# Masking a product instead of a matrix, and splitting one subtraction over two engines, in a chunked delta rule

## The chip, the cores and the metric

One Trainium2 chip; the program runs on its 8 cores, each of which computes 64 of the 512 positions. There is no exchange between the cores: a core computes the parts of the recurrent scan that its positions need from the other chunks by itself. The metric is the device time of the slowest core in microseconds (us). Engines are named as in the profile: PE is TensorE (PEld its weight loads), DVE is VectorE, ACT is ScalarE, POOL is GpSimd, SP is SyncE, whose queue issues the DMAs. Lines (L1034) are lines of the kernel before.

## The reference, cut to what matters

The layer has three token mixers side by side (windowed attention, a gated DeltaNet in both directions, cross-attention to 256 memory tokens), merged through sigmoid gates, and then a convolutional gated MLP. All is float32.

```
L   = where(strict, (k*beta) @ k.T * decay, 0);  A = L + I           # per chunk of 64, per head
sol = triangular_solve(A, [v*beta, k*beta*exp(gc)])                  # unit diagonal
v_new = u - w @ S;  o = q_in @ S + qk @ v_new;  S = S*exp(gl) + k_up.T @ v_new
merged = g_attn*(y_attn @ w_br_attn) + g_dn*(y_dn @ w_br_dn) + g_mem*(y_mem @ w_br_mem)
x = x + merged @ w_out;   x = x + (silu(a) * b) @ w_down,   [a|b] = conv3(rmsnorm(x) @ w_up) + bias
```

The change touches the triangular solve and the gates of `merged`.

## The kernel before, in words

**Slots.** Each core treats its own chunk and the seven others as five slots. Slots 1 to 4 hold two other chunks each, one on the lower and one on the upper 64 partitions, and give the matrices by which the state passes through a chunk. Slot 0 is the core's own chunk in both directions. Every tile of a slot has 128 partitions and 8 heads of 64 columns, 128x512.

**The inverse in six levels.** For every slot the inverse of A is built by doubling. The strict part is in tile `nn`. At level l a mask (`pair_mask(l)`) keeps the entries that join two neighbouring blocks of 2^l rows. Tile `yx` holds the inverse so far, as X (`yx[:, b, 1]`) and transposed as Y (`yx[:, b, 0]`). A level has two stages:

- `levw(s, l)`: W = masked `nn` times X. POOL makes the masked matrix (`nm`, two buffers by l % 2, L2220) and says `nm_made`; PE multiplies (L1034); ACT copies the bank to `wx` (L1642).
- `levy(s, l)`: X's product and Y's product with W in two banks (L1048, L1052), and DVE subtracts both from `yx` (L2019, L2022). The last level makes one product only.

Level 0 has no W: PE turns the masked matrix itself (L1022, L1026) and DVE subtracts it from the identity (L2008, L2009).

**Ahead of the levels** stand `decs` and `dec`: POOL builds an operand (L2201, `b_made`), PE sums it (L992), ACT takes the exponential (L1639), POOL masks it (L2206, L2207), PE multiplies keys by keys (L1011) and DVE forms `nn` (L2002). **Behind them** stand `uw` (L1068) and `mn` (L1096). For `uw` and `mn` POOL makes two scaled key tiles (L2226, L2227) and a scaled identity, which it writes over `nn` (L2232), and DVE forms the slot's matrix `MN` from it (L2033, L2034). Then the chunks are chained (`chain`, L1111, DVE L2049), scanned (`scanv`, `scans`), and normalised.

**The order.** One list, `ORDER`, is walked by every engine: each engine's program is the list with the stages in which it has a part. An engine therefore works strictly in list order, and a wait of one instruction holds all behind it. The list is made by `walk_order`. Five lanes of slots, 1, 2, 3, 4, 0, run staggered by `LANE_APART = 8` stages of 15, so that the end of one slot alternates with the beginning of the next; where two stages meet, the older slot's goes first:

```
levy(s,3) decs(t) | levw(s,4) dec(t) | levy(s,4) levw(t,0) | levw(s,5) levw(t,1) | levy(s,5) levy(t,1) | ...
```

**The fill.** Between the stages of the lanes stands independent work for PE, dealt out in proportion to weights (`WEIGHTS`): products with streamed weights (`mkv`, `gate`, `by`, `up`, one "unit" of 512 KB at a time, L881, L885 and L961), and the small steps of attention and of the memory branch. The `gate` products make the three gates, the `by` products the branches times their output weights; ACT makes tanh of a gate (L1499) in tile `tg`, DVE multiplies it with the branch (L1782). In the list of before, the first half of gate 1 stands with the attention; then come `by` 0, the second half of gate 1, `by` 1 and gate 2. `tg` has room for one gate, so ACT's tanh of gate 1 waits until DVE has used gate 0.

**Banks.** PSUM has four banks for streamed products (`G_N`) and four for the small ones (`D_N`), each given out in rotation. PE counts finished fills up in two semaphores, `g_full` and `d_full`, and a reader waits for the number of its fill; readers count up `g_free` and `d_free` of a bank when they have emptied it, and PE waits for those before it fills the bank again.

**Weights.** SP loads units in list order into a ring of buffers that grows as tiles of earlier stages come free (L766), and waits for PE to have used the unit that had the buffer. The weights of `mkv` are split in two parts by ACT (L1402) and DVE (L1700).

Of the kernel before, what the change touches and what calls it, by code (L numbers as in the profile page):

```python
# [292 lines left out]
def walk_order():  # L293
# [17 lines left out]

    others = halves("gate", 0) + halves("gate", 1)[:8]
    attention = [("mkT",), ("aT",), ("mqT",)] + [("bias_keys", i) for i in range(4)] + [("mscore",), ("attn_s", 0), ("attn_m", 0), ("attn_e", 0), ("mscale",), ("attn_d", 0),
# [3 lines left out]
    by = halves("by", 0)  # L317
    fill += by[:4] + [("edge_q",)] + by[4:] + [("edge_m",)] + halves("gate", 1)[8:] + halves("by", 1) + halves("gate", 2)
    fill = flat(fill)
# [120 lines left out]
def encoder_layer(nc, W, out, stop=None):  # L440
# [7 lines left out]
    with ctx:  # L448
# [123 lines left out]
        osq = after("osq", [P, 4, T])  # L572
        tg = after("tg", [P, 2, RES_W])
        here = at_end[0]
# [60 lines left out]
        attn_max, attn_exp, attn_scaled, mem_max, mem_scaled = (signal(n) for n in ("attn_max", "attn_exp", "attn_scaled", "mem_max", "mem_scaled"))  # L635
        b_made, em_made, nm_made, kk_made, egl_made, state_made = (signal(n) for n in ("b_made", "em_made", "nm_made", "kk_made", "egl_made", "state_made"))
        edge_squared, edge_root, edge_product, edge_copied, edge_exp, edge_ready, beta_folded, squares_made, o_root = (signal(n) for n in (
# [44 lines left out]
        def of_nth(st):  # L682
            return NTH[st]

        def x_fill(s, l):
# [126 lines left out]
        def _(pe):  # L812
# [201 lines left out]
            def levw(s, l):  # L1014

                f, b = D_FIRST[st], buffer(s)
                if l == 0:
                    x_bank, y_bank = d_claim(f), d_claim(f + 1)
                    pe.wait_ge(nm_made, of_nth(st) + 1)
                    for g in range(2):  # L1020
                        moving = nm[half_rows[g], b, 0].rearrange("p h c -> p (h c)")
                        mm(y_bank[half_rows[1 - g], :], const("ident64", half_rows[g]), moving, start=True, stop=True)  # L1022
                        for h in range(4 * g, 4 * g + 4):
                            for hf in range(2):
                                r = half_rows[hf]
# [4 lines left out]
                pe.wait_ge(nm_made, of_nth(st) + 1)  # L1030
                evacuated(x_fill(s, l - 1))
                for h in range(DH):
                    for g in range(2):
                        last = mm(bank[half_rows[1 - g], h * CHUNK:(h + 1) * CHUNK], nm[half_rows[g], b, l % 2, h, :], yx[half_rows[g], b, 1, h, :], start=True, stop=True)  # L1034
                last.then_inc(d_full, 1)

            def levy(s, l):
# [3 lines left out]
                evacuated(D_FIRST[("levw", s, l)])  # L1041
                evacuated(y_fill(s, l - 1))
                for h in range(DH):
# [342 lines left out]
        def _(act):  # L1386
# [57 lines left out]
            def product_out(key):  # L1444
# [43 lines left out]
                elif kind == "gate":  # L1488

                    _, b = key  # L1490
                    if b == 2:

                        for fd in range(D_FIRST[("dec", 0)], D_FIRST[("dec", 0)] + 2):
                            act.wait_ge(d_free[fd % D_N], fd // D_N + 1)
                    if b == 1:

                        act.wait_ge(*g_freed(G_FIRST[("by", 0)]))
                    for src, dst in zip(wide_filled(fg), parts_of((tgd if b == 2 else tg)[:])):
                        ins = activation(dst, src, ACT.Tanh, scale=0.5)  # L1499
# [23 lines left out]
            for place_, st in enumerate(order):  # L1523
# [160 lines left out]
        def _(dve):  # L1684
# [79 lines left out]
            def product_out(key):  # L1764
# [13 lines left out]
                elif kind == "by":  # L1778
                    b = key[1]
                    g_evacuated(G_FIRST[("gate", b)])  # L1780
                    for src, t_, m_ in zip(wide_filled(fg), parts_of(tg[:]), parts_of(merged[:])):
                        ins = v.scalar_tensor_tensor(t_ if b else m_, t_, 1.0, src, ALU.add, ALU.mult)  # L1782
                    ins.then_inc(g_free[fg % G_N], 1)
                    if b:
                        g_evacuated(fg)
                        v.tensor_tensor(merged[:], merged[:], tg[:], ALU.add).then_inc(m_summed, 1)
                elif kind == "bd":
# [19 lines left out]
            for place_, st in enumerate(order):  # L1807
# [195 lines left out]
                elif kind == "levw":  # L2003
# [3 lines left out]
                    if l == 0:  # L2007
                        free(v.tensor_tensor(yx[:, b, 1], eye, heads(filled(f)[:, :]), ALU.subtract), f)  # L2008
                        free(v.tensor_tensor(yx[:, b, 0], eye, heads(filled(f + 1)[:, :]), ALU.subtract), f + 1)  # L2009
                    elif (s, l) == (0, LEVELS - 1):  # L2010
                        free(v.tensor_tensor(wx[:, b], eye, heads(filled(f)[:, :]), ALU.subtract), f)
                elif kind == "levy":
# [4 lines left out]
                    else:  # L2017
                        evacuated(x_fill(s, l - 1))
                        free(v.tensor_tensor(yx[:, b, 1], yx[:, b, 1], heads(filled(f)[:, :]), ALU.subtract), f)  # L2019
                        if l < LEVELS - 1:  # L2020
                            evacuated(y_fill(s, l - 1))
                            free(v.tensor_tensor(yx[:, b, 0], yx[:, b, 0], heads(filled(f + 1)[:, :]), ALU.subtract), f + 1)  # L2022
                elif kind == "uw":
# [3 lines left out]
                elif kind == "mn":  # L2027
                    s, b = a[0], buffer(a[0])
                    dve.wait_ge(egl_made, of_nth(st) + 1)
                    for h in range(2):  # L2030
                        bank = filled(f + h)[:, :].rearrange("p (i m c) -> p i m c", i=4, m=2)
                        dst = MN[:, 2 * (s - 1) + h]
                        v.tensor_tensor(dst[:, :, 0, :], nn[:, b, 4 * h:4 * h + 4, :], bank[:, :, 0, :], ALU.subtract)  # L2033
                        free(v.tensor_copy(dst[:, :, 1, :], bank[:, :, 1, :]), f + h)  # L2034
# [75 lines left out]
        def _(pool):  # L2110
# [23 lines left out]
            for place_, st in enumerate(order):  # L2134
# [68 lines left out]
                elif kind == "dec":  # L2203
# [4 lines left out]
                    if s == 0:  # L2208
                        link(ins)
                        ins = g_.tensor_tensor(dec[:, b, 0], dec[:, b, 0], wide(b_slot[:, s, :]), ALU.mult)  # L2210
                    say(ins, em_made)
                elif kind == "levw":
                    s, l = a
                    b = buffer(s)
                    if l == 0:
                        for fk in range(D_FIRST[("dec", s)], D_FIRST[("dec", s)] + 2):
                            pool.wait_ge(d_free[fk % D_N], fk // D_N + 1)
                    if l >= 2:
                        pool.wait_ge(d_full, D_FIRST[("levw", s, l - 2)] + (2 if l == 2 else 1))
                    say(g_.tensor_tensor(nm[:, b, l % 2], nn[:, b], eight(pair_mask(l)), ALU.mult), nm_made)  # L2220
                    if l == LEVELS - 1:
# [6 lines left out]
                        if s:  # L2228

                            eye = const("ident64").unsqueeze(1).to_broadcast([P, 4, CHUNK])  # L2230
                            for h in range(2):
                                ins = g_.tensor_tensor(nn[:, b, 4 * h:4 * h + 4, :], eye, wide(e_gl[:, s, h, :]), ALU.mult)  # L2232
                            say(ins, egl_made)
# [84 lines left out]
```

## Time and profile before

| | |
|---|---|
| median of 3 runs | 477.45 us (475.74 to 479.57) |
| the profiled execution | 478.04 us |
| its span on the slowest core (core 4) | 476.2 us |
| spans of all cores | 464.8 to 476.2 us |
| mean granted clock of PE on core 4 | 0.967 |
| busy on core 4: PE, DVE, ACT, POOL | 415.3, 211.2, 157.0, 105.6 us |
| mean rate of the DMA engines | 179 GB/s |

The profile shows one execution on its slowest core. Times start at the first instruction. A row of the timeline has the start, the time taken, engine, line, operation, the tile written and those read, the number of instructions merged into the row, and, in brackets, how long the engine had been idle before it and which engine and line ended that ("issue" is idle time for which the profile shows no releaser). PE's granted clock has two levels, 2.4 GHz (1.0) and 1.2 GHz (0.5).

### The profile page before, as it was taken

The page shows a single profiled execution, that of the slowest core. Times are in us where ns is not written, and L with a number is a line of the kernel's source. Part 1 is how long each engine was busy: PE and PEld are TensorE (multiplying, and loading weights), DVE is VectorE, ACT ScalarE, POOL GpSimd, SP SyncE. Part 2 cuts the span into 40 slices and gives each one's busy share as a digit, 9 for nine tenths or more (in the row PEclk, how much of TensorE's full clock was granted, in tenths as well). Part 3 has the DMA queues.
Part 4 walks back from the last instruction along what each step waited for, and adds up shares of the span by engine and source line. Part 5 has one row for each costly group of instructions (what it writes and reads, how often), then busy time and mean ns, then how long its engine had stood idle before and what let it go on. Part 6 is the DMA issues. An engine that isn't in the chain of part 4 may idle for free.

```text
span 476.2 us, 14772 instructions; the slowest of 8 cores (464.8 to 476.2 us)
## 1 busy us (share of the span) xinstructions
PE 415.3 (87%) x6582; PEld 269.6 (57%) x6582; DVE 211.2 (44%) x466; ACT 157.0 (33%) x338; POOL 105.6 (22%) x101
## 2 busy tenths in 40 slices
PE   1589999968897879998898997969688889999996
PEld 1489998438454557775556664537444644444531
DVE  1857896136416674741593542145412210333530
ACT  3734872346454333232232131110003121433420
POOL 0250000213522290275554255120000000000000
PEclk9999999998899898999998999989899989999999
DMA  7972222482154122258141129564599989999941
GB/s 218 345 237 90 90 89 68 119 256 90 45 175 138 45 92 63 73 159 255 47 136 45 47 92 295 195 218 140 183 312 332 340 285 329 315 337 341 325 160 23
DMA packets 23705, 85.07 MB, mean 179 GB/s; under 512 B 2627, under 2 KB 3419, under 8 KB 23515
## 3 DMA queue, kind: packets, MB, share of 16 engines
q1 hardware_dynamic: 23643, 84.14, 54.2%
q8 instruction: 52, 0.85, 0.8%
q14 instruction: 10, 0.08, 0.1%
HBM read 83.85 MB, written 0.27 MB: 177 GB/s over the span
## 4 chain that ended last, share of the span: by engine, by line
PE 76%; DVE 10%; issue 6%; ACT 4%; DMA 3%; SPq 0%; DVEq 0%; ACTq 0%
PE g_bank L881 17%; PE g_bank L951 11%; PE g_bank L885 9%; PE d_bank L1034 5%; PE g_bank L961 5%; PE d_bank L1048 4%; PE g_bank L864 4%; PE g_bank L871 3%; PE d_bank L841 2%; DMA xt<-in_xs 2%; PE g_bank L873 2%; PE d_bank L849 1%; DMA raw<-in_stream 1%; DVE sc L1951 1%; PE d_bank L1111 1%
## 5 line engine op out<-in xcount | busy, mean ns | idle before, releaser
L2220 POOL TENSOR_TENSOR nm<-nn,cst 128x512 f32<-128x512 f32 x30 | 41.4, 1380 | 45.3 <-PE d_bank L1034 27.5
L1034 PE MATMUL d_bank<-yx,nm 64*64 64x64 f32 x800 | 30.4, 228 | 11.2 <-issue 6.0
L1034 PEld LDWEIGHTS d_bank<-yx,nm 64*64 64x64 f32 x800 | 27.1, 141 | 22.2 <-issue 19.3
L881 PE MATMUL g_bank<-raw,ho 128*32 128x512 f32 x248 | 35.7, 609 | 1.5 <-DVE dnc L1773 1.1
L2019 DVE TENSOR_TENSOR yx<-yx,d_bank 128x512 f32<-128x512 f32 x24 | 16.4, 685 | 46.0 <-PE d_bank L1052 24.2
L1048 PEld LDWEIGHTS d_bank<-wx,yx 64*64 64x64 f32 x768 | 25.3, 138 | 18.6 <-issue 17.1
L1773 DVE SCALAR_TENSOR_TENSOR dnc<-g_bank,par,dnc 128x270 f32<-128x270 f32 x64 | 28.9, 494 | 14.8 <-ACT dnc L1458 13.9
L1700 DVE TENSOR_TENSOR w_lo<-raw,w_hi 128x1024 fp32r<-128x1024 f32 x18 | 23.1, 1290 | 25.4 <-ACT w_hi L1402 25.4
L1048 PE MATMUL d_bank<-wx,yx 64*64 64x64 f32 x768 | 28.6, 225 | 5.3 <-ACT wx L1642 4.6
L1642 ACT COPY wx<-d_bank 128x512 f32<-128x512 f32 x24 | 14.0, 585 | 53.3 <-PE d_bank L1034 53.3
L951 PE MATMUL g_bank<-hT_hi,w_hi 128*128 128x274 f32 x128 | 27.9, 300 | 1.3 <-DVE hT_lo L1761 1.3
L951 PE MATMUL g_bank<-hT_lo,w_hi 128*128 128x274 f32 x128 | 27.5, 297 | 0.0
L951 PE MATMUL g_bank<-hT_hi,w_lo 128*128 128x274 f32 x128 | 27.4, 296 | 0.0
L2094 DVE SCALAR_TENSOR_TENSOR u_c<-d_bank,par,u_c 128x64 f32<-128x64 f32 x44 | 9.5, 277 | 39.9 <-ACT u_c L1674 39.8
L1052 PE MATMUL d_bank<-yx,wx 64*64 64x64 f32 x640 | 23.7, 223 | 2.0 <-issue 2.0
L1402 ACT CAST w_hi<-raw 128x1024 fp32r<-128x1024 f32 x18 | 18.7, 1047 | 15.5 <-DMA raw<-in_stream 8.1
L841 PE MATMUL d_bank<-cst,xt 128*128 128x128 f32 x40 | 9.8, 428 | 15.9 <-DMA cst<-in_consts 9.7
L951 PEld LDWEIGHTS g_bank<-hT_hi,w_hi 128*128 128x128 f32 x128 | 21.0, 197 | 2.3 <-DVE hT_lo L1761 1.7
L1052 PEld LDWEIGHTS d_bank<-yx,wx 64*64 64x64 f32 x640 | 20.7, 135 | 2.2 <-issue 2.2
L951 PEld LDWEIGHTS g_bank<-hT_lo,w_hi 128*128 128x128 f32 x128 | 21.1, 197 | 0.0
L951 PEld LDWEIGHTS g_bank<-hT_hi,w_lo 128*128 128x128 f32 x128 | 21.1, 196 | 0.0
L885 PE MATMUL g_bank<-raw,he 128*32 128x256 f32 x248 | 20.6, 397 | 0.0
(432 smaller groups left out, 845.8 us busy)
## 6 DMA issues: line engine op xcount, KB each, us to landing
raw<-in_stream SPq DMA_DIRECT2D x67, 512.0 KB, 4.7
raw_more<-in_stream SPq DMA_DIRECT2D x29, 512.0 KB, 8.6
raw_late<-in_stream SPq DMA_DIRECT2D x21, 512.0 KB, 9.4
raw_hi<-in_stream SPq DMA_DIRECT2D x18, 512.0 KB, 8.1
raw_chain<-in_stream SPq DMA_DIRECT2D x9, 512.0 KB, 7.9
xt<-in_xs SPq DMA_DIRECT2D x5, 512.0 KB, 10.1
cst<-in_consts SPq DMA_DIRECT2D x1, 1519.5 KB, 18.5
mx<-in_mem SPq DMA_DIRECT2D x1, 1024.0 KB, 6.8
```

The lines of the kernel that those rows point to most:

```text
L841: last = nc.tensor.transpose(bank[:, i * rows:(i + 1) * rows], src, perm)
L864: last = mm(bank[OWN * h + q:OWN * h + q + 32, :], act_[:, kt, q:q + 32], w[:, 512 * h:512 * h + 512], start=first, stop=final)
L881: last = mm(bank[OWN * h + q:OWN * h + q + 32, :], own[:, q:q + 32], w[:, 512 * h:512 * h + 512], start=first, stop=final)
L885: last = mm(beside[32 * j:32 * j + 32, 0:256].rearrange("p (g c) -> p g c", g=2), borders, columns[:, j // 2, j % 2], start=first, stop=final)
L951: last = mm(banks[b][:, 0:BANK_W], w[:, k, :], x_[:, kt, b * BANK_W:(b + 1) * BANK_W], start=start, stop=stop)
L961: last = mm(banks[b][:, :], x_[:, kt, b * P:(b + 1) * P], w[:, k, :], start=start, stop=stop)
L1034: last = mm(bank[half_rows[1 - g], h * CHUNK:(h + 1) * CHUNK], nm[half_rows[g], b, l % 2, h, :], yx[half_rows[g], b, 1, h, :], start=True, ...
L1048: last = mm(banks[0][half_rows[1 - g], cols], yx[r, b, 0, h, :], wx[r, b, h, :], start=True, stop=True)
L1052: last = mm(banks[1][r, cols], wx[r, b, h, :], yx[r, b, 0, h, :], start=True, stop=True)
L1700: v.tensor_tensor(lo_of(u), raw_of(u), hi_of(u).bitcast(F), ALU.subtract).then_inc(lo_made, 1)
L1773: ins = v.scalar_tensor_tensor(y, g_filled(fg + b)[:, j:j + n], param("conv", j * 12 + (c + 4) % 12), y, ALU.mult, ALU.add)
L2220: say(g_.tensor_tensor(nm[:, b, l % 2], nn[:, b], eight(pair_mask(l)), ALU.mult), nm_made)
```

## The change

1. POOL makes the masked matrix for level 0 alone. From level 1 on PE multiplies with `nn` itself, and DVE multiplies the product W with the level's mask while it moves it from PSUM to `wx`; in the last level of slot 0 it then subtracts the result from the identity in a second, linked instruction. ACT's copy of W goes.
2. In `levy` up to level 4, ACT copies Y's product to `nm[:, b, 1]` and POOL subtracts that from Y. PE's next `levy` waits for POOL (`y_updated`), as does ACT's next copy. DVE subtracts X alone.
3. The scaled identity for `mn` goes to `nm[:, b, 0]`, as `nn` is now read up to the last level. POOL's level 0 mask waits for the `MN` of the slot that had the buffer.
4. `tg` has a place for each of the first two gates, ACT's wait for `by` 0 goes, and the second half of gate 1 is listed ahead of `by` 0, with gate 1's first half, so that the order is gate 0, gate 1, `by` 0, `by` 1, gate 2.

```
-    others = halves("gate", 0) + halves("gate", 1)[:8]
+    others = halves("gate", 0) + halves("gate", 1)
...
-    fill += by[:4] + [("edge_q",)] + by[4:] + [("edge_m",)] + halves("gate", 1)[8:] + halves("by", 1) + halves("gate", 2)
+    fill += by[:4] + [("edge_q",)] + by[4:] + [("edge_m",)] + halves("by", 1) + halves("gate", 2)
...
-        tg = after("tg", [P, 2, RES_W])
+        tg = after("tg", [P, 2, 2, RES_W])
...  PE, levw and levy
-                pe.wait_ge(nm_made, of_nth(st) + 1)
                 evacuated(x_fill(s, l - 1))
...
-                        last = mm(bank[half_rows[1 - g], h * CHUNK:(h + 1) * CHUNK], nm[half_rows[g], b, l % 2, h, :], yx[half_rows[g], b, 1, h, :], start=True, stop=True)
+                        last = mm(bank[half_rows[1 - g], h * CHUNK:(h + 1) * CHUNK], nn[half_rows[g], b, h, :], yx[half_rows[g], b, 1, h, :], start=True, stop=True)
...
-                evacuated(y_fill(s, l - 1))
+                if l == 1:
+                    evacuated(y_fill(s, 0))
+                else:
+                    pe.wait_ge(y_updated, Y_NTH[("levy", s, l - 1)] + 1)
...  ACT
-                    if b == 1:
-                        act.wait_ge(*g_freed(G_FIRST[("by", 0)]))
...
-                    if a[1] and a != (0, LEVELS - 1):
-                        free(copy(wx[:, buffer(a[0])].rearrange("p h c -> p (h c)"), filled(f)[:, :]), f)
+                    pass
                 elif kind == "levy":
+                    if a[1] < LEVELS - 1:
+                        if a[1] > 1:
+                            act.wait_ge(y_updated, Y_NTH[("levy", a[0], a[1] - 1)] + 1)
+                        free(copy(nm[:, buffer(a[0]), 1].rearrange("p h c -> p (h c)"), filled(f + 1)[:, :]), f + 1)
...  DVE
-                    elif (s, l) == (0, LEVELS - 1):
-                        free(v.tensor_tensor(wx[:, b], eye, heads(filled(f)[:, :]), ALU.subtract), f)
+                    else:
+                        pairs = pair_mask(l).unsqueeze(1).to_broadcast([P, DH, CHUNK])
+                        ins = v.tensor_tensor(wx[:, b], heads(filled(f)[:, :]), pairs, ALU.mult)
+                        if (s, l) == (0, LEVELS - 1):
+                            link(ins)
+                            ins = v.tensor_tensor(wx[:, b], eye, wx[:, b], ALU.subtract)
+                        free(ins, f)
...
-                        if l < LEVELS - 1:
-                            evacuated(y_fill(s, l - 1))
-                            free(v.tensor_tensor(yx[:, b, 0], yx[:, b, 0], heads(filled(f + 1)[:, :]), ALU.subtract), f + 1)
...  POOL
+                elif kind == "levy":
+                    s, l = a
+                    b = buffer(s)
+                    if l < LEVELS - 1:
+                        pool.wait_ge(d_free[(f + 1) % D_N], (f + 1) // D_N + 1)
+                        say(g_.tensor_tensor(yx[:, b, 0], yx[:, b, 0], nm[:, b, 1], ALU.subtract), y_updated)
...
-                    if l >= 2:
-                        pool.wait_ge(d_full, D_FIRST[("levw", s, l - 2)] + (2 if l == 2 else 1))
-                    say(g_.tensor_tensor(nm[:, b, l % 2], nn[:, b], eight(pair_mask(l)), ALU.mult), nm_made)
+                        if of_nth(("decs", s)) >= 2:
+                            fm = D_FIRST[("mn", of_nth(("decs", s)) - 1)]
+                            for h in range(2):
+                                pool.wait_ge(d_free[(fm + h) % D_N], (fm + h) // D_N + 1)
+                        say(g_.tensor_tensor(nm[:, b, 0], nn[:, b], eight(pair_mask(0)), ALU.mult), nm_made)
```

## Rows read from the trace of the kernel before

**Rows 1.** Busy time by stretch: us, busy of PE, PEld, DVE, ACT, POOL; clock, DMA.
```profile
137.00:345.00 208.00, 182.44 (x4006) 121.92 (x4004) 102.03 (x192) 54.11 (x110) 79.64 (x68) 0.96 0.41 133
345.00:476.00 131.00, 121.76 (x1656) 57.56 (x1648) 33.33 (x121) 33.48 (x89) 0.54 (x2) 0.97 0.85 282
```
**Rows 2.** The DMA queue's waits: total us, times, longest.
```profile
SPq L766 <- PE g_bank L885: 203.1, 82, 11.9
```
**Rows 3.** Groups by line: busy us, mean ns, idle before and releasers.
```profile
L2220 POOL TENSOR_TENSOR nm<-nn,cst 128x512 f32<-128x512 f32 x30 | 41.4, 1380 | 45.3 <-PE d_bank L1034 27.5 <-PE d_bank L1026 9.0 <-DVE nn L2002 5.6
L2207 POOL TENSOR_TENSOR dec<-dec 128x512 f32<-128x512 f32 x5 | 6.5, 1302 | 0.4
L2201 POOL TENSOR_TENSOR dec<-g_slot,cst 128x512 f32<-128x512 f32 x5 | 5.2, 1044 | 25.3 <-PE d_bank L1096 22.4 <-PE d_bank L841 2.9
...
L1642 ACT COPY wx<-d_bank 128x512 f32<-128x512 f32 x24 | 14.0, 585 | 53.3 <-PE d_bank L1034 53.3
...
L2019 DVE TENSOR_TENSOR yx<-yx,d_bank 128x512 f32<-128x512 f32 x24 | 16.4, 685 | 46.0 <-PE d_bank L1052 24.2 <-PE d_bank L1048 21.8
```
**Rows 4.** Timeline: X's subtraction of level 3, then decs; slots 2 and 0.
```profile
158.38 0.69 DVE L2019 TENSOR_TENSOR yx<-yx,d_bank 128x512 f32<-128x512 f32 x1 [2.48 <-PE d_bank L1052]
160.07 1.05 PE L992 MATMUL d_bank<-dec,cst 128*128 128x512 f32 x1
...
274.45 0.69 DVE L2019 TENSOR_TENSOR yx<-yx,d_bank 128x512 f32<-128x512 f32 x1 [0.88 <-PE d_bank L1052]
275.68 0.70 PE L992 MATMUL d_bank<-dec,cst 128*128 128x512 f32 x1
```
**Rows 5.** Timeline: X's subtraction of level 4, then levw level 0; slots 3, 0.
```profile
208.51 0.69 DVE L2019 TENSOR_TENSOR yx<-yx,d_bank 128x512 f32<-128x512 f32 x1 [1.02 <-PE d_bank L1052]
210.32 0.64 PE L1022 MATMUL d_bank<-nm,cst 64*64 64x512 f32 x1
...
282.95 0.69 DVE L2019 TENSOR_TENSOR yx<-yx,d_bank 128x512 f32<-128x512 f32 x1 [0.26 <-PE d_bank L1052]
284.42 0.64 PE L1022 MATMUL d_bank<-nm,cst 64*64 64x512 f32 x1
```
**Rows 6.** Timeline: slot 2's level 0 and the memory norm ahead of it.
```profile
169.06 0.64 PE L1022 MATMUL d_bank<-nm,cst 64*64 64x512 f32 x1
169.41 1.63 DVE L1754 TENSOR_TENSOR tmp<-mq_n 128x384 f32<-128x384 f32 x1
171.07 0.55 DVE L1755 TENSOR_REDUCE st_m<-tmp 128x3 f32<-128x384 f32 x1
...
172.00 0.20 ACT L1425 ACTIVATE st_m<-st_m 128x3 f32<-128x3 f32 x1 [2.82 <-DVE st_m L1734]
```
**Rows 7.** Timeline: TensorE's waits at levw (1,5), (2,1), (3,2) and (0,1).
```profile
172.70 1.15 PE L1034 MATMUL d_bank<-yx,nm 64*64 64x64 f32 x32 [0.62 <-DVE yx L2019]
...
176.72 1.15 PE L1034 MATMUL d_bank<-yx,nm 64*64 64x64 f32 x32 [2.20 <-issue]
...
227.07 1.15 PE L1034 MATMUL d_bank<-yx,nm 64*64 64x64 f32 x32 [2.08 <-issue]
...
290.35 1.15 PE L1034 MATMUL d_bank<-yx,nm 64*64 64x64 f32 x32 [1.51 <-issue]
```
**Rows 8.** Timeline: the softmax scalings and the transposes behind them.
```profile
247.53 3.29 DVE L1951 TENSOR_SCALAR sc<-sc,st_s 66x322 f32<-66x322 f32 x3
...
251.57 0.47 PE L1269 MATMUL d_bank<-cst,sc 66*128 66x66 f32 x4 [0.79 <-DVE sc L1951]
...
276.44 1.27 DVE L1951 TENSOR_SCALAR sc<-sc,st_s 66x322 f32<-66x322 f32 x4
...
277.76 0.95 PE L1269 MATMUL d_bank<-cst,sc 66*128 66x66 f32 x12 [0.96 <-DVE sc L1951]
```
**Rows 9.** Timeline: the first branch product on DVE, and levw (0,3).
```profile
311.61 1.02 DVE L1782 SCALAR_TENSOR_TENSOR merged<-tg,g_bank 128x512 f32<-128x512 f32 x2 [11.59 <-PE g_bank L885]
...
315.18 1.98 PE L1034 MATMUL d_bank<-yx,nm 64*64 64x64 f32 x32 [3.71 <-DVE yx L2019]
```

More of the change, by code:

```diff
@@ L635, in encoder_layer @@
         attn_max, attn_exp, attn_scaled, mem_max, mem_scaled = (signal(n) for n in ("attn_max", "attn_exp", "attn_scaled", "mem_max", "mem_scaled"))
-        b_made, em_made, nm_made, kk_made, egl_made, state_made = (signal(n) for n in ("b_made", "em_made", "nm_made", "kk_made", "egl_made", "state_made"))
+        b_made, em_made, nm_made, kk_made, egl_made, state_made, y_updated = (signal(n) for n in ("b_made", "em_made", "nm_made", "kk_made", "egl_made", "state_made", "y_updated"))
         edge_squared, edge_root, edge_product, edge_copied, edge_exp, edge_ready, beta_folded, squares_made, o_root = (signal(n) for n in (
@@ L683, in of_nth @@
             return NTH[st]
+        Y_NTH = {st: i for i, st in enumerate(st for st in ORDER if st[0] == "levy" and st[2] < LEVELS - 1)}
         def x_fill(s, l):
@@ L1018, in levw @@
                     x_bank, y_bank = d_claim(f), d_claim(f + 1)
-                    pe.wait_ge(nm_made, of_nth(st) + 1)
+                    pe.wait_ge(nm_made, of_nth(("decs", s)) + 1)
                     for g in range(2):
@@ L1029, in levw @@
                 bank = d_claim(f)
-                pe.wait_ge(nm_made, of_nth(st) + 1)
                 evacuated(x_fill(s, l - 1))
@@ L1494, in product_out @@
                             act.wait_ge(d_free[fd % D_N], fd // D_N + 1)
-                    if b == 1:
-                        act.wait_ge(*g_freed(G_FIRST[("by", 0)]))
-                    for src, dst in zip(wide_filled(fg), parts_of((tgd if b == 2 else tg)[:])):
+                    for src, dst in zip(wide_filled(fg), parts_of(tgd[:] if b == 2 else tg[:, b])):
                         ins = activation(dst, src, ACT.Tanh, scale=0.5)
@@ L1780, in product_out @@
                     g_evacuated(G_FIRST[("gate", b)])
-                    for src, t_, m_ in zip(wide_filled(fg), parts_of(tg[:]), parts_of(merged[:])):
+                    for src, t_, m_ in zip(wide_filled(fg), parts_of(tg[:, b]), parts_of(merged[:])):
                         ins = v.scalar_tensor_tensor(t_ if b else m_, t_, 1.0, src, ALU.add, ALU.mult)
@@ L1785, in product_out @@
                         g_evacuated(fg)
-                        v.tensor_tensor(merged[:], merged[:], tg[:], ALU.add).then_inc(m_summed, 1)
+                        v.tensor_tensor(merged[:], merged[:], tg[:, 1], ALU.add).then_inc(m_summed, 1)
                 elif kind == "bd":
@@ L2032, in _ @@
                         dst = MN[:, 2 * (s - 1) + h]
-                        v.tensor_tensor(dst[:, :, 0, :], nn[:, b, 4 * h:4 * h + 4, :], bank[:, :, 0, :], ALU.subtract)
+                        v.tensor_tensor(dst[:, :, 0, :], nm[:, b, 0, 4 * h:4 * h + 4, :], bank[:, :, 0, :], ALU.subtract)
                         free(v.tensor_copy(dst[:, :, 1, :], bank[:, :, 1, :]), f + h)
@@ L2228, in _ @@
                         if s:
+                            pool.wait_ge(d_full, D_FIRST[("levw", s, 0)] + 2)
                             eye = const("ident64").unsqueeze(1).to_broadcast([P, 4, CHUNK])
                             for h in range(2):
-                                ins = g_.tensor_tensor(nn[:, b, 4 * h:4 * h + 4, :], eye, wide(e_gl[:, s, h, :]), ALU.mult)
+                                ins = g_.tensor_tensor(nm[:, b, 0, 4 * h:4 * h + 4, :], eye, wide(e_gl[:, s, h, :]), ALU.mult)
                             say(ins, egl_made)
```

## The prediction

> **What bounds the kernel now.** I read the busy time by stretches first. In the 208 us from 137 to 345, where the five slots are solved, TensorE is busy for 182 us; in the last 131 us for 122 [rows 1]. So TensorE's own queue sets the time, and what can change is the 26 us in which it stands still in the first of these stretches. The DMA queue's waits come next: it waited 82 times for one gate/up line of TensorE alone, to get a buffer back [rows 2]. Weights are fetched as fast as TensorE gives up buffers, so a microsecond won or lost in the slots reaches the end whole. Then I read prices from the groups by line [rows 3], and last the order of time around each place where the change puts a new wait or takes one away.
>
> **What the change does per level.** GpSimd's masks of levels 1 to 5 go, 25 of the 30 in L2220's group; TensorE multiplies with the unmasked matrix and DVE applies the mask while it empties the bank. That is 24 DVE products in the place of 24 ACT copies: 0.69 us (as L2019, same shape, one operand in PSUM) for 0.59 [rows 3]. DVE loses 20 subtractions of Y. Their product is now copied by ACT (0.59) and subtracted by GpSimd (1.30, as L2207, the product of two whole tiles) [rows 3]. Totals barely move: GpSimd has 5 instructions fewer, ACT 4, DVE 5 more. TensorE's matmuls stay. What moves is who waits for whom.
>
> **Y itself is covered.** Copy and subtraction need 0.59 + 1.30 and two hand-offs, about 2.1 us. Before the next levy, TensorE runs levw (1.15, [rows 7]) behind a DVE subtraction (0.69) and ahead of a DVE mask (0.69): 2.5 us at the least. If that cover were gone, each of 20 levels would pay up to 2.1.
>
> **What is queued behind it is not.** GpSimd works in program order. In the merged order levy(s,3) stands just ahead of decs of the next slot, and levy(s,4) just ahead of that slot's levw level 0. So the next slot's first operand (L2201) and its level 0 mask (L2220), which GpSimd now makes early, stand behind a subtraction that can't start before TensorE has finished the levy. TensorE waits for both: decs for b_made, levw level 0 for nm_made. That happens four times each.
>
> *decs.* From the moment when DVE starts X's subtraction (ACT's copy can start then too): copy 0.59, subtraction 1.30, operand 1.04, three hand-offs of 0.1 (an estimate: the square root of [rows 6] starts within 0.1 of the mean's end, the transposes of [rows 8] 0.05 behind their scaling). Sum 3.23. TensorE reaches decs 1.69 us behind that moment in slot 2 and 1.23 in slot 0, the first and the last [rows 4]; the four leads together are 4.6. Stall: 4 x 3.23 - 4.6 = 8.3.
>
> *levw level 0.* The mask, 1.30 without a neighbour, takes the operand's place: 3.49. Slots 3 and 0 leave 1.81 and 1.47 [rows 5], slots 3, 4 and 0 together 4.7. Stall: 3 x 3.49 - 4.7 = 5.8.
>
> *Slot 2 is worse.* ACT takes the memory norm's square root ahead of levy(1,4)'s copy, and that root waits for DVE's split, squares and mean. It ends at 172.2 [rows 6]. All this follows TensorE, 1.5 later by the stall at decs. It wins back some 1.1: the squares took 1.63 beside a masking GpSimd, their reduction 0.55 without [rows 6], and after the change GpSimd stands idle there. So the root ends at 172.6. Then the chain of 3.49: TensorE at 176.1 in place of 169.06, so 7.0, of which 1.5 is counted: 5.5. Without the gain it is 6.6, which I keep for the range.
>
> **A neighbour's price.** Three softmax scalings took 3.29 us while GpSimd was masking, four took 1.27 when it was idle [rows 8]: 1.1 against 0.32 each. In slot 4 the new subtraction and mask on GpSimd come to stand beside such scalings; if GpSimd is held as DVE was, they end up to 4 x 0.32 = 1.3 later. No row has a subtraction of two tiles beside a scaling, so the sum takes 0, as for the undisturbed masks, and the range 0 to 1.3. The Trainium skill (SBUF — State Buffer, "Who interferes with whom") has DVE and GpSimd share a pair of SBUF ports as an exclusive lock, which the loser waits out for the other's whole instruction. The trace agrees in kind, with 1.1 for 0.32; by that rule the sum would take the 1.3.
>
> **DVE in front of a levy.** At three places the mask stands in DVE's queue behind other work where ACT's copy did not: a weight split (level 2 of slot 1), the maxima of the second attention half (level 3 of slot 4), and the identity's subtraction with its link in the last level of slot 0. By one DVE instruction of this shape each (0.69), less the 0.2 that DVE saves by the Y subtraction gone ahead of it (an estimate): 1.5 in all; bounds 0 and 3.
>
> **What goes away.** (a) TensorE's waits for masks or for DVE's doubled subtraction at the slots' levels: 0.62, 2.20, 2.08 and 1.51 [rows 7], 6.4. Levw needs only X now. What is late next there is the level 0 mask, counted above. (b) The two waits for the softmax scaling, 0.79 and 0.96 [rows 8]: with TensorE held up by the new stalls DVE has time for them, 1.75. (c) The gate. In the order of before, the first product with a branch weight ends inside the second gate's product. The semaphore of full banks counts in order, so DVE waited 11.59 us at the front of its queue until the second gate was done; X of slot 0's level 2 stood behind it, TensorE waited 3.71, and its next levw ran at half rate, 1.98 for 1.15 [rows 9, 7]. With its own tile the gate's product is finished first and that wait has no cause: 3.71 + 0.83 = 4.5. DMA units only change places, and wait in buffers.
>
> **Sum.** Added 8.3 + 5.8 + 5.5 + 1.5 = 21.1; taken away 6.4 + 1.75 + 4.5 = 12.7. Net +8.4 on an execution of 478.04 (span 476.2), which is 0.6 above the runs' median of 477.45: 485.8. Its own range is 480 to 492. The low end: longer leads and 3 us fewer in the stalls of slot 2 and of DVE. The high end: the dearer slot 2 (1.1), the neighbour (1.3), DVE's bound (1.5) and two more stretches at half rate of the kind seen behind the 3.71 us stall, 0.8 or more each.
>
> **Rivals.** *It cancels.* If TensorE arrives later at the hand-overs for other reasons, each stall shrinks and the net falls into 477.45 +- 4.8. For: the leads differ by more than 1 us from slot to slot, and eight stalls hang on them. Against: for that a cover has to grow by 0.45 at each of the eight.
>
> *Faster.* GpSimd's queue lets the hand-overs pass: with 25 masks less it reaches them idle, the eight stalls go to nothing and 12.7 - 1.5 is left: 466. It decides where the average stall falls below 0.8 us (6.4 us over eight; the net is then -4.8). For: GpSimd idled 25 us ahead of the sums' operand before [rows 3]. Against: idling doesn't help an instruction that must wait for TensorE, and 3.2 us don't fit in leads of 1.2 to 1.8.
>
> *The gate's wait stays* (DVE meets the branch product early for another reason): 4.5 dearer, 490.3. Against: by the new order nothing is open when it ends.
>
> **Numbers.** Over 1% here is 4.8 us, about what a measurement of this kernel tells from no change. Chances: forecast 0.59, gate stays 0.03, cancels 0.25, faster 0.13. So slower 0.62, same 0.25, faster 0.13. The range of 474 to 492 leaves out most of the faster case and the far ends. Time: 485.8.
>
> **What would show it.** In the changed profile: new waits of TensorE for GpSimd at decs (about 1.5 to 2.9) and at levw level 0 (1.7 to 2.1, slot 2 over 4); no wait for DVE of 3 us near 315, and no DVE wait of 11 us for the branch product; ACT's Y copy of slot 1's level 4 behind the square root. The forecast is wrong if TensorE's waits at these eight places add up to less than 12 us, or if levy waits for Y at the plain levels.

## The result and the profile after

The changed kernel took 491.02 us (median of 4 runs, 486.20 to 493.52) against 477.95 for the kernel before; the ratio is 1.0225, interval 1.0114 to 1.0336, which leaves open whether it is over 2%. Run once more beside the experiments it was 1.0273 (1.0224 to 1.0322), and that closer figure is used below. Ratios are of runs in the faster of the two states in which executions come (two of the first four of the changed kernel), and for the same reason the row "mask alone" in the table below is the mean of the four cores of the undisturbed die. A time given beside a ratio is the ratio times the kernel before on the same chip. Forecast were 485.8 us and "slower": the direction held, the stalls came at the places that were named, and the size was short by some 5 us.

The profiled execution took 490.93 us (span 489.1 on core 2). I cut both slowest cores at the same work: from the first decs to the first product of the V scan, and from there to the end. Columns as in [rows 1]. Before:

```profile
121.00:337.90 216.90, 192.07 (x4066) 126.69 (x4067) 104.13 (x204) 60.41 (x120) 85.53 (x73) 0.96 0.39 124
337.90:476.20 138.30, 126.82 (x1740) 59.92 (x1740) 36.34 (x129) 33.48 (x89) 0.54 (x2) 0.96 0.86 282
```

After:

```profile
120.80:354.60 233.80, 197.84 (x4066) 130.88 (x4066) 110.29 (x209) 57.67 (x116) 77.57 (x68) 0.92 0.36 115
354.60:489.10 134.50, 123.34 (x1740) 59.13 (x1740) 36.28 (x129) 33.50 (x89) 0.53 (x2) 0.98 0.87 290
```

TensorE does the same 4066 matmuls, but the slots last 16.9 us longer on these two cores. Only 11.1 of it is idle time of TensorE (36.0 for 24.8); the other 5.8 is the same matmuls taking longer, with the mean granted clock at 0.92 for 0.96. Of the idle time, 5.6 us on core 2 after and 2.9 on core 4 before are stops between matmuls that wait for no semaphore ("issue"); on the mean of all cores they are 3.4 for 3.0, so they are next to no part of the loss. The tail doesn't get slower. POOL is busy 8 us less, and the kernel is slower all the same.

TensorE's waits in the slots after the change (engine, line and what it waited for; total us, times, longest):

```profile
PE d_bank L1024 <- POOL nm L2235: 10.5, 4, 4.6
PE d_bank L994 <- POOL dec L2207: 8.4, 4, 2.8
PE d_bank L1052 <- DVE wx L2016: 6.6, 4, 4.1
```

The first two did not exist before at these places: levw level 0 waiting for its mask, decs waiting for its operand. The third is the masks on DVE; its longest, 4.1 us, stood there before under another name, as told below. The timelines show how the first two come about; first decs of slot 3, then the level 0 of slot 2:

```profile
204.66 0.69 DVE L2028 TENSOR_TENSOR yx<-yx,d_bank 128x512 f32<-128x512 f32 x1 [1.21 <-PE d_bank L1056]
205.38 1.28 POOL L2223 TENSOR_TENSOR yx<-yx,nm 128x512 f32<-128x512 f32 x1 [4.01 <-ACT nm L1647]
206.74 1.04 POOL L2207 TENSOR_TENSOR dec<-g_slot,cst 128x512 f32<-128x512 f32 x1
207.93 1.10 PE L994 MATMUL d_bank<-dec,cst 128*128 128x512 f32 x2 [1.79 <-POOL dec L2207]
...
172.02 0.20 ACT L1429 ACTIVATE st_m<-st_m 128x3 f32<-128x3 f32 x1 [1.25 <-DVE st_m L1738]
172.13 0.57 ACT L1647 COPY nm<-d_bank 128x512 f32<-128x512 f32 x1
172.84 1.26 POOL L2223 TENSOR_TENSOR yx<-yx,nm 128x512 f32<-128x512 f32 x1 [5.58 <-ACT nm L1647]
174.18 1.27 POOL L2235 TENSOR_TENSOR nm<-nn,cst 128x512 f32<-128x512 f32 x1
175.60 1.08 PE L1024 MATMUL d_bank<-nm,cst 64*64 64x512 f32 x1 [4.58 <-POOL nm L2235]
```

POOL stood idle for 4.0 and 5.6 us before the subtraction, then did it, and only then the operand or mask that TensorE was waiting for. From DVE's start at 204.66 to decs at 207.93 it is 3.27 us (forecast: 3.23). In slot 2 ACT's copy comes right behind the root, which ends at 172.22. And the first matmul behind that stall takes 1.08 us where it took 0.64 before [rows 6].

**All cores, all kernels.** One core's idle time differs by some microseconds from the next, so the table takes means over the eight cores of one profiled execution. Stretch: first decs to the V scan's first matmul. Waits: TensorE's idle times of over 0.18 us in it. Matmuls: the rest of the stretch. Low clock: time of the stretch with the granted clock at its lower level, 1.2 GHz. All in us.

| kernel | ratio to before | stretch | waits | matmuls | low clock |
|---|---|---|---|---|---|
| before | 1 | 215.7 | 23.4 | 192.3 | 19.2 |
| changed | 1.0225 | 228.9 | 33.0 | 196.0 | 30.7 |
| changed, once more | 1.0273 | 228.4 | 32.9 | 195.4 | 30.3 |
| GpSimd hands over first | 0.9911 | 212.6 | 21.1 | 191.5 | 17.9 |
| ... decs alone | 1.0120 | 221.7 | 28.8 | 193.0 | 25.6 |
| ... mask alone | 1.0034 | 216.7 | 24.5 | 192.2 | 18.8 |
| Y on DVE | 0.9816 | 206.5 | 17.4 | 189.1 | 10.7 |
| gate alone | 0.9935 | 212.0 | 21.3 | 190.7 | 14.5 |
| ACT copies before root | 1.0219 | 224.6 | 31.5 | 193.1 | 23.5 |
| mask three times | 1.0447 | 238.5 | 41.4 | 197.2 | 40.1 |
| Y on DVE, GpSimd beside | 0.9888 | 210.3 | 20.6 | 189.7 | 14.5 |
| Y on DVE, two jobs later | 0.9858 | 209.4 | 18.6 | 190.9 | 16.2 |
| Y on DVE, norm later | 0.9728 | 203.0 | 14.5 | 188.5 | 8.1 |

A straight line through the thirteen rows has the matmuls take 0.29 us more for each us at the lower clock, and no row lies over 0.9 us from it (worked out from the last two columns).

### The profile page after: what moved, and what is told of

The parts are those of the page before. It is cut to its first block, busy times and chain, and to the rows that moved or that the text cites. A ratio compares the mean times of both kernels' runs of the same rounds, so it can differ in the third digit from the quotient of the medians.

```text
span 489.1 us, 14769 instructions; the slowest of 8 cores (474.4 to 489.1 us)
## 1 busy us (share of the span) xinstructions
PE 417.1 (85%) x6582; PEld 272.5 (56%) x6582; DVE 217.3 (44%) x471; ACT 154.2 (32%) x334; POOL 97.5 (20%) x96
## 4 chain that ended last, share of the span: by engine, by line
PE 73%; DVE 9%; issue 6%; ACT 5%; POOL 3%; DMA 3%; SPq 0%; POOLq 0%; DVEq 0%; ACTq 0%
PE g_bank L883 16%; PE g_bank L953 10%; PE g_bank L887 8%; PE d_bank L1035 5%; PE d_bank L1052 4%; PE g_bank L963 4%; PE g_bank L866 4%; PE g_bank L873 3%; PE d_bank L843 2%; DMA xt<-in_xs 2%; POOL yx L2223 2%; PE g_bank L875 1%; PE d_bank L851 1%; PE d_bank L1028 1%; DMA raw<-in_stream 1%
## 5 line engine op out<-in xcount | busy, mean ns | idle before, releaser
L2223 POOL TENSOR_TENSOR yx<-yx,nm 128x512 f32<-128x512 f32 x20 | 25.9, 1295 | 137.6 <-ACT nm L1647 134.5
L2016 DVE TENSOR_TENSOR wx<-d_bank,cst 128x512 f32<-128x512 f32 x25 | 17.2, 688 | 41.6 <-PE d_bank L1035 41.6
L1647 ACT COPY nm<-d_bank 128x512 f32<-128x512 f32 x20 | 11.7, 585 | 75.6 <-PE d_bank L1056 75.5
L1035 PEld LDWEIGHTS d_bank<-yx,nn 64*64 64x64 f32 x800 | 27.0, 141 | 14.7 <-issue 13.4
L883 PE MATMUL g_bank<-raw,ho 128*32 128x512 f32 x232 | 33.0, 641 | 1.1 <-DVE dnc L1777 1.1
L1035 PE MATMUL d_bank<-yx,nn 64*64 64x64 f32 x800 | 30.6, 229 | 1.6 <-issue 1.5
L1406 ACT CAST w_hi<-raw 128x1024 fp32r<-128x1024 f32 x18 | 18.6, 1046 | 20.0 <-PE g_bank L963 14.7
## 6 DMA issues: line engine op xcount, KB each, us to landing
raw_late<-in_stream SPq DMA_DIRECT2D x21, 512.0 KB, 11.1
cst<-in_consts SPq DMA_DIRECT2D x1, 1519.5 KB, 18.9
```

What stands on the lines that cost most here:

```text
L883: last = mm(bank[OWN * h + q:OWN * h + q + 32, :], own[:, q:q + 32], w[:, 512 * h:512 * h + 512], start=first, stop=final)
L2223: say(g_.tensor_tensor(yx[:, b, 0], yx[:, b, 0], nm[:, b, 1], ALU.subtract), y_updated)
```

## The experiments

**1. Who is on the path: GpSimd's order.** In GpSimd's program the next slot's operand and mask go ahead of the Y subtraction in front of them:

```
+pool_order = list(order)
+for st in order:
+    if (st[0] == "decs" and of_nth(st)) or (st[0] == "levw" and st[2] == 0 and of_nth(("decs", st[1]))):
+        ... move st ahead of the last levy(s, l < LEVELS - 1) before it
-for place_, st in enumerate(order):
+for place_, st in enumerate(pool_order):
```

> The changed kernel with one thing different: in GpSimd's program the first operand of the next slot (decs) stands ahead of the Y subtraction of level 3, and the next slot's level 0 mask ahead of the Y subtraction of level 4. Nothing else moves; TensorE's order is the same. Theory (GpSimd's program order): both hand-overs are made early, TensorE's waits for GpSimd at decs (8.4 us in the changed kernel's profile) and at levw level 0 (10.5) fall to under 2 together, and the time falls by 15 to 22, to 466 to 474. Rival 1 (the cost lies in DVE's masks or in the chain of ACT's copy and GpSimd's subtraction at every level): it stays at 484 to 491. Rival 2 (TensorE meets other waits where these were, so that the stalls only move): the two waits go, but others of like size appear at levy or levw, and the time falls by less than 8.

Measured: 0.9911 (0.9866 to 0.9956), 473.2 us on a before of 477.4; 17 us less than the changed kernel. TensorE's waits for GpSimd in the slots are down to 0.3 us on the mean of the cores, and the one that is left longest is another:

```profile
PE d_bank L1052 <- DVE wx L2016: 11.2, 6, 5.3
```

So the two hand-overs carry the loss, not the chain of copy and subtraction itself, which is still there at all 20 levels.

**2 and 3. Each hand-over by itself.** The same code with one of the two conditions.

> The changed kernel, in GpSimd's program only the next slot's first operand (decs) put ahead of the Y subtraction of level 3; the level 0 mask stays behind that of level 4. Theory: the waits at decs (8.4 us) go, those at levw level 0 (10.5) stay within 1.5 of what they were; with the half-rate stretches behind them the time is 7 to 12 less than the changed kernel's 488.7 (ratio 1.0225 on 477.95), so 477 to 482. Rival (one stall feeds the other, so that the second grows when the first goes): less than 4 is won.

> The changed kernel, in GpSimd's program only the next slot's level 0 mask put ahead of the Y subtraction of level 4; decs stays behind that of level 3. Theory: the waits at levw level 0 (10.5 us, slot 2 with ACT's root 4.6 of it) go, those at decs stay near 8.4; 8 to 13 are won, so 476 to 481. If the prices of the two hand-overs are independent, the gains of this run and of the decs run add up to that of the run with both, within 3 us. Rival (the wait behind slot 1's Y copy and the memory norm's root only moves to levy level 5, which needs that Y): less than 6 is won and TensorE waits 2 us or more for Y at slot 1's level 5.

Measured: decs alone 1.0120 (1.0073 to 1.0168), mask alone 1.0034 (1.0000 to 1.0067). Against 1.0273 that is 7.3 and 11.4 us, together 18.7, where both at once gave 17.3: they add up within the 3 us expected. The absolute time for decs alone (483.2) missed the 477 to 482 expected, which was set against the changed kernel's first, lower ratio, and a new wait took part of the gain: TensorE's wait for wx rose from 6.5 to 10.5 us (experiment 7 says why). The remaining hand-over kept its size in each run: 9.8 for the mask, 8.2 for decs. The rival for slot 2, a wait for Y at level 5, did not show.

**4. The other way out: Y back on DVE.** DVE subtracts both products out of the banks; masks on DVE and the gate's tile stay.

```
-free(copy(nm[:, b, 1], filled(f + 1)), f + 1)            # ACT; shortened, as are the lines below
...
-say(g_.tensor_tensor(yx[:, b, 0], yx[:, b, 0], nm[:, b, 1], ALU.subtract), y_updated)   # GpSimd
...
+free(v.tensor_tensor(yx[:, b, 0], yx[:, b, 0], heads(filled(f + 1)[:, :]), ALU.subtract), f + 1)   # DVE
```

> The changed kernel with Y's subtraction back on DVE, straight out of the bank, as in the kernel before: no copy by ACT, no subtraction by GpSimd; the masks of W stay on DVE and the gate keeps its own tile. Theory (GpSimd's program order): nothing that waits for a levy is left in GpSimd's queue, so the waits at decs and at levw level 0 go as in the run with GpSimd's order changed; DVE's 20 subtractions of 0.69 us lie beside levw. 466 to 474. Rival 1 (DVE is the bound once it has masks and both subtractions): TensorE waits for wx at levy and for yx at levw, 0.5 us or more at each of 20 levels, and the time is 478 or more.

Measured: 0.9816 (0.9763 to 0.9869), 468.6. So the change is two changes: masks on DVE with the gate's tile win 1.8%, and Y by way of ACT and GpSimd loses 4.6% of before (1.0273 - 0.9816), 21.8 us. Its stretch is 22.2 shorter than the changed kernel's (mean of the two profiles): 15.6 fewer waits, 6.6 less for the same matmuls.

**5. The gate by itself**, on the kernel before (part 4 of the change, which the expectation calls the third):

```
-others = halves("gate", 0) + halves("gate", 1)[:8]
+others = halves("gate", 0) + halves("gate", 1)
...
-tg = after("tg", [P, 2, RES_W])
+tg = after("tg", [P, 2, 2, RES_W])
...
```

> The kernel before with the third part of the change alone: the second branch's gate gets its own tile and its whole product comes ahead of the branch products in TensorE's order; masks and Y as before. Theory: DVE's wait of 11.59 us for the first branch product and TensorE's wait of 3.71 behind it go, and the levw behind that stall runs at full rate: 4.5 less than before, 473 (ratio 0.988 to 0.993). Rival (TensorE meets another wait there, because the units of the branch products come later): 477 to 479, with a wait of 2 us or more between 305 and 325.

Measured: 0.9935 (0.9902 to 0.9967), 3.1 us less (1.6 to 4.7), short of the 4.5 expected but with it inside the interval; the stretch is 3.7 shorter, the tail 1.6 longer in the one profile. The wait behind the branch product is gone: the wait of levw for DVE's yx falls from 4.3 to 0.6 us on the mean of the cores. The opposite, masks on DVE without this part, has no run. By the program alone, in the old order DVE would wait at the front of its queue for the first branch product until the second gate is done, and the mask that TensorE needs on the way to that end would stand behind it; so what the masks on DVE are worth by themselves stays open.

**6. The dose: the level 0 mask three times.**

```
+for _ in range(2 if of_nth(("decs", s)) else 0):
+    link(g_.tensor_tensor(nm[:, b, 0], nn[:, b], eight(pair_mask(0)), ALU.mult))
 say(g_.tensor_tensor(nm[:, b, 0], nn[:, b], eight(pair_mask(0)), ALU.mult), nm_made)
```

> The changed kernel with the level 0 mask of slots 2, 3, 4 and 0 written three times by GpSimd in place of once (the same values): a dose on the suspected wait. Theory: GpSimd's queue is the path, so TensorE's waits at levw level 0 rise by 4 x 2 x 1.35 = 10.8 us, from 10.5 to about 21. If a microsecond of such waits costs what the nine profiles so far show (the matmuls of the stretch take about 0.34 us more for each us of waiting, by the lower granted clock), the stretch from the first decs to scanv grows by 14.5 us on the mean of the cores, from 228.9 to 243; by the waits alone it would be 239.7. Rival (GpSimd's mask is not on the path): under 3 more.

> The changed kernel itself once more, beside the others, to narrow its ratio (1.0225, interval 1.0114 to 1.0336). By the waits counted in its profile (9.6 us more than before on the mean of the cores) alone it would be 1.020; with the matmuls that run at half rate behind them (13.2 more in the stretch) 1.028.

Measured: 1.0447 (1.0401 to 1.0492), beside 1.0273 for the changed kernel on the same chip: 8.3 us. The 1.0273 itself lies where waits and slower matmuls together had it (1.028), not the waits alone (1.020). The waits of the kernel with three masks:

```profile
PE d_bank L1024 <- POOL nm L2237: 21.3, 4, 7.3
PE d_bank L994 <- POOL dec L2207: 8.1, 4, 2.8
```

The wait rose by 10.8, as worked out: GpSimd's queue is the path. The second half of the expectation failed. The stretch grew by 10 us and not by 14.5: other waits shrank by 2.4 (the stops without a semaphore, 3.4 to 1.0 on the mean of the cores), and the matmuls took only 1.5 more though the low clock lasted 9.6 longer. So a microsecond of waiting cost less in matmul time here than in the profiles from which the 0.34 was worked out.

**7. A busy neighbour.** Experiments 1 and 4 differ by 0.95%, with DVE doing 20 instructions fewer in the slower one. Here GpSimd subtracts beside DVE, for nobody:

```
+say(g_.tensor_tensor(nm[:, b, 1], nn[:, b], nn[:, b], ALU.subtract), y_updated)   # on the run with Y on DVE
```

> The run with Y on DVE, with GpSimd doing a subtraction of the same shape at the same 20 places (of other tiles, its result used by nobody and waited for by nobody) and the two hand-overs ahead of it, as in the run with GpSimd's order changed. That run and the run with Y on DVE differ by 0.95% (ratios 0.9911 and 0.9816). Theory (a busy GpSimd slows DVE's instructions beside it): TensorE's waits for DVE's wx at levy rise from 7.3 us towards the 10.6 of the run with GpSimd's order changed, and the time goes to 471 to 476 (ratio 0.988 to 0.996). Rival (the chain of copy and subtraction costs it, or the different load of ACT): the waits stay near 7.3 and the time at 466 to 470.

Measured: 0.9888 (0.9845 to 0.9931), and the wait for wx at levy is 10.2 us for 7.3 on the mean of the cores. The ratio's interval overlaps that of experiment 4, so it is the waits that show it. The timelines of DVE and GpSimd up to slot 1's level 3, first without the added subtraction:

```profile
128.35 1.04 POOL L2203 TENSOR_TENSOR dec<-g_slot,cst 128x512 f32<-128x512 f32 x1
...
152.72 0.56 DVE L1751 TENSOR_TENSOR room<-aq_n 128x384 f32<-128x384 f32 x1
155.93 0.68 DVE L2009 TENSOR_TENSOR wx<-d_bank,cst 128x512 f32<-128x512 f32 x1
```

and with it:

```profile
152.46 1.61 DVE L1697 TENSOR_TENSOR w_lo<-raw,w_hi 128x1024 fp32r<-128x1024 f32 x1 [1.18 <-ACT w_hi L1403]
154.12 1.25 DVE L1751 TENSOR_TENSOR room<-aq_n 128x384 f32<-128x384 f32 x1
158.02 0.68 DVE L2009 TENSOR_TENSOR wx<-d_bank,cst 128x512 f32<-128x512 f32 x1
...
150.82 1.04 POOL L2226 TENSOR_TENSOR nm<-nn 128x512 f32<-128x512 f32 x1 [5.20 <-DVE yx L2021]
151.94 1.05 POOL L2210 TENSOR_TENSOR dec<-g_slot,cst 128x512 f32<-128x512 f32 x1
153.06 1.90 POOL L2211 TENSOR_TENSOR dec<-b_slot,cst 128x512 f32<-128x512 f32 x1
```

The square of aq_n took 1.25 us for 0.56, GpSimd's own product 1.90 for the usual 1.04 to 1.05. It is the mask behind them that comes late; the mask itself, which reads a bank, keeps its time, here with GpSimd idle (0.68) and beside a GpSimd product too (on the eight cores of this run 66 masks lay mostly beside one, and none took over 0.70). What meets DVE's norm is decs' operand and not the added subtraction: the subtraction of level 2 (150.82) holds the operand back until 151.94, where GpSimd made it at 128.35 without. So program order stands behind this wait too. The same rows explain the extra wait in experiments 1 and 2 (5.3 for 4.1), where the square takes 1.26 beside the same 1.90. The Trainium skill (SBUF — State Buffer, "SBUF: two separate sides") has a DVE instruction with two inputs in SBUF and a GpSimd instruction that reads SBUF take one pair of ports in turn, the later one waiting out the other's whole instruction. The trace agrees in kind: the square starts when GpSimd's product has 0.84 us still to run, and takes 0.69 longer.

**8. Slot 2 by itself.** In ACT's program alone the copy of level 4 of slot 1 is put ahead of the memory norm's root:

```
+at = act_order.index(("mqnorm",))
+act_order[at:at + 2] = act_order[at + 1], act_order[at]
```

> The changed kernel, in ACT's program only the copy of Y's product of slot 1's level 4 put ahead of the memory norm's square root; nothing else. Theory: ACT can copy at 169.5 (when levy has ended) and not at 172.1, so GpSimd's subtraction and mask end 2.6 us earlier, TensorE's wait at slot 2's level 0 falls from 4.58 to about 2.0, and 2.6 to 3.5 are won on the ratio of 1.0225: 485 to 486.5. Rival (the mask is held up by something else than the root): the wait stays over 4.

Measured: slot 2's wait fell from 4.58 to 2.40 (expected: 2.0), the sum at level 0 from 10.5 to 8.4. The ratio, 1.0219 (1.0139 to 1.0298), lies 2.6 us under the 1.0273, but the intervals overlap, and against the 1.0225 from which 485 to 486.5 was worked out nothing is won: the wait shows it, the time doesn't.

**9. DVE's order, first try**, on the run with Y on DVE:

```
+for st, behind in ((("anorm",), ("levw", 1, 3)), (("attn_m", 1), ("levw", 4, 3))):
+    order.remove(st)
+    order.insert(order.index(behind) + 1, st)
```

> The run with Y on DVE, and two DVE jobs put behind the mask that TensorE waits for: the sums of squares of the first attention norm behind slot 1's level 3 (levw), the maxima of the second attention half behind slot 4's level 3. Theory (DVE's program order sets these waits, as GpSimd's set the others): TensorE's waits for wx there, 4.1 and 1.6 us, fall under 0.5 each, and 5 to 7 are won on the run with Y on DVE (ratio 0.9816): 462 to 465, ratio 0.967 to 0.974. Rival (DVE has no room: X of the same level then comes late): less than 2 won, and TensorE waits 2 us or more for yx at the next levw.

Measured: 0.9858 (0.9803 to 0.9914), nothing won. The expected waits did shrink (4.1 to 0.8, where under 0.5 was expected, and the 1.6 is gone), but 1.9 came at the next level of slot 1, and the maxima, put later, made the softmax late:

```profile
PE d_bank L1273 <- DVE sc L1951: 5.1, 2, 5.0
PE d_bank L1052 <- DVE wx L2012: 4.3, 5, 1.9
```

The transposes (L1273) now wait 5 us: the rival's kind of outcome, at another place than the one it named.

**10. DVE's order, second try.** The maxima stay; the attention norm's two jobs each move one step: `(("anorm",), ("levw", 1, 3)), (("anorm2",), ("levw", 1, 4))`.

> The run with Y on DVE, and the first attention norm's two DVE jobs each put one step later in the merged order: its sums of squares behind slot 1's level 3 (levw), its scalings behind slot 1's level 4. The maxima of the second attention half stay where the changed kernel has them: putting them behind the mask made the transposes of the softmax wait 5 us. Theory: the wait for wx at slot 1's level 3 goes from 4.1 us to under 0.8 and the 1.9 at level 4 of the run with the masks ahead does not come; 3 to 5 are won on the ratio of 0.9816: 463 to 466, ratio 0.970 to 0.976. Rival (DVE is full in that stretch, whatever the order): under 1.5 won, and as much wait at levy level 4, at levw level 4 or at slot 2's level 0.

Measured: 0.9728 (0.9677 to 0.9779), 465.0: the fastest here, 2.7% ahead of the kernel before and 5.3% ahead of the changed one. Against experiment 4 the intervals just overlap; the stretch is 3.5 shorter. Its waits:

```profile
PE d_bank L1052 <- DVE wx L2012: 3.2, 4, 1.6
PE d_bank L1027 <- POOL nm L2228: 3.1, 3, 2.0
```

The wait for wx is halved (7.3 to 3.4 on the mean of the cores); 1.9 of it comes back at slot 2's level 0 (1.1 to 3.0), where DVE's norm now stands ahead of the product that the mask needs.

## Why the prediction was right, and where it fell short

**What bounds it.** Held: all of the loss lies in the slots' stretch (215.7 to 228.7, mean of the two profiles), none in the tail (133.1 to 132.6). The signs of being wrong did not come: the eight waits add up to 18.9 us on core 2, and no levy waits for Y.

**decs, 8.3.** Measured 8.4 on core 2 (1.69, 1.79, 2.80, 2.12), 8.2 on the mean; gone in experiment 2. The longest, 2.80, is slot 4, whose lead before was 0.37 (DVE at 238.94, decs at 239.31) and not one of the 1.2 to 1.8 that the rivals speak of; the sum had it right.

**levw level 0, 5.8 in slots 3, 4 and 0.** Measured 1.60, 2.39 and 1.94: 5.9. **Slot 2, 5.5:** the wait is 4.58, 0.9 less. The mechanism is as described, root first and the copy behind it; experiment 8 takes 2.2 of it away.

**DVE ahead of a levy, 1.5.** Measured 1.22, 0.98 and 1.01 at the three places (the last, shown as "issue", ends 0.1 us behind the identity's subtraction on DVE): 3.2, just over the upper bound of 3. What I left out: the longest wait for a mask, 4.1 us at slot 1's level 3, is no price of the change. It stood there before, as a wait for ACT's copy behind the root of the same norm (4.3), and now ends with DVE's mask behind the sums that the root waited for. The change only renames it; experiment 10 removes it.

**The neighbour, 0 to 1.3.** In slot 4 GpSimd's subtraction and mask did come to stand beside the softmax scalings:

```profile
256.54 4.71 DVE L1955 TENSOR_SCALAR sc<-sc,st_s 66x322 f32<-66x322 f32 x4
...
256.26 1.26 POOL L2223 TENSOR_TENSOR yx<-yx,nm 128x512 f32<-128x512 f32 x1 [4.88 <-ACT nm L1647]
257.60 1.27 POOL L2235 TENSOR_TENSOR nm<-nn,cst 128x512 f32<-128x512 f32 x1
```

(In [rows 8] GpSimd was masking only up to 248.43; from 248.51 on it made the scaled keys.) GpSimd kept its 1.26 and 1.27 us, and DVE's four scalings took 4.71 for 1.27 [rows 8]. So the 0 was right, as GpSimd was not the one held; and the transposes behind the scalings wait only 0.4 us, since TensorE was held up meanwhile. A price shows elsewhere, at DVE's norms: about 3 us of waits in experiment 7.

**What goes away.** (a) All four waits of [rows 7] are gone. (b) The softmax waits fell from 1.7 to 0.4, 1.3 for the 1.75 credited. (c) The gate: DVE waits 0.75 us for the first branch product in place of 11.59 [rows 9], and TensorE's 3.71 is gone:

```profile
332.76 1.02 DVE L1786 SCALAR_TENSOR_TENSOR merged<-tg,g_bank 128x512 f32<-128x512 f32 x2 [0.75 <-PE g_bank L887]
```

By itself it is worth 3.1 (1.6 to 4.7), and 4.5 was credited.

**The term that was mis-sized: the clock.** As waits alone, the sum had 21.1 added and 6.4 + 1.75 + 3.71 taken away: +9.2. Counted on all cores the waits grew by 9.6, from 23.4 to 33.0. That they agree so closely is in part luck, as misses cancel in it: slot 2 cost 0.9 less, DVE's three places 1.7 more. But the sum's only clock term was a gain, 0.83 us for one levw back at full rate, and half-rate stretches behind new stalls came in for the high end alone. In fact the time at the lower level rose from 19.2 to 30.5 us in the stretch and the same matmuls took 3.4 us longer. With +3.4 for -0.83 the forecast would have been 490.0, for 491.0 measured. Four of the eight new waits on core 2 have a fall of the clock beside them. Columns as in [rows 1], the stretches cut where the granted clock changes:

```profile
173.80:180.60 6.80, 5.00 (x42) 3.92 (x42) 1.28 (x2) 0.00 (x0) 4.81 (x6) 0.50 0.01 4
180.60:245.50 64.90, 59.01 (x1263) 41.31 (x1262) 34.23 (x56) 17.98 (x34) 25.09 (x22) 1.00 0.41 123
245.50:252.30 6.80, 6.18 (x48) 2.69 (x50) 1.86 (x4) 2.87 (x10) 3.87 (x4) 0.50 0.07 30
259.10:262.50 3.40, 3.40 (x44) 2.11 (x44) 3.06 (x4) 0.00 (x0) 3.16 (x4) 0.51 0.03 5
289.90:296.70 6.80, 6.61 (x116) 5.08 (x116) 2.12 (x6) 1.55 (x4) 3.40 (x3) 0.50 0.01 2
```

The waits of 4.58, 2.80, 2.39 and 2.12 us end at 175.60, 246.12, 259.02 and 288.58; those of slot 3 (1.79 and 1.60, ending at 207.93 and 218.16) lie in the second row, at the upper level. It is not the same on every core: on core 0 the 1.79 has a fall behind it. The 3.71 us of [rows 9], with a levw at half rate behind it, had shown one such pair before. How much a wait costs in clock stays open: experiment 4 against the changed kernel has 6.6 us for 15.6 of waits, experiment 6 only 1.5 for 8.4.

That 491.0 lies inside the sum's own range, 480 to 492, is in part luck too. Of the 5.5 us that make its high end, slot 2's 1.1 and the neighbour's 1.3 did not come; the clock took their place with more than the 1.6 set down for it.

**The rivals.** "It cancels" fell, since the leads did not grow. "Faster" needs the hand-overs to pass, which the program's order does not let them do; put in front by hand they gave 473.2, not 466. The missing 7 us are, as far as the waits tell, in part the neighbour's price, in part a smaller gain from the gate; no run splits them. "The gate's wait stays" gave 490.3, close to the time measured, by a mechanism that the trace excludes.

## What to carry to other kernels

When work is handed to another engine, look less at its busy time than at what is queued behind it there: an instruction that must wait for the critical engine makes everything behind it late, however idle the engine is. What the critical engine needs next, and what can be made early, belongs ahead of such an instruction in that engine's program; here that was worth 3.6% (1.0273 to 0.9911). And price waits on TensorE with the matmuls behind them, which may run at the lower clock.

## What the runs showed of the hardware

- Between the kernel before and the changed one the matmuls grew by 3.4 us beside 9.6 of waits: over these kernels the same matmuls of the stretch took from 188.5 us with 8 us at 1.2 GHz to 197.2 with 40.
- DVE and GpSimd slowed each other both ways at the norm (0.56 to 1.25 us, and 1.04 to 1.90); at the softmax scalings DVE alone was slowed (1.27 to 4.71 for four, GpSimd at 1.26 and 1.27). DVE's masks, which read a bank and a constant, did not change (at most 0.70).
